# Three step streams per chunk, one table of PSUM claims, and squares of norms added in pairs

**Profile.** One profiled execution on the slowest core, in us unless ns is written; L12 is line 12 of the kernel. 1 busy time (PEld: TensorE's weight loads), 2 busy tenths in 40 slices (PEclk: granted clock), 3 DMA queues, 4 the chain that ended last, 5 costly groups with the idle time before them and its releaser, 6 DMA issues.

```text
span 1960.6 us, 30081 instructions; the slowest of 8 cores (1950.0 to 1960.6 us)
## 1 busy us (share of the span) xinstructions
PE 1733.0 (88%) x9340; PEld 811.5 (41%) x9340; DVE 1421.2 (72%) x2486; ACT 1061.5 (54%) x1730; POOL 159.2 (8%) x293
## 2 busy tenths in 40 slices
PE   3948774699699999999999999999899999999996
PEld 1733232244344444444444454344444443444442
DVE  6786658865778687776887788768886797664444
ACT  6755454654356556556466555654655565344332
POOL 0220011002200011001100110010100010000000
PEclk9869997899899999999999999999999999999998
DMA  8677875578988755466646664565547653634351
GB/s 169 183 204 151 214 247 163 150 227 228 244 202 272 240 203 191 151 210 230 227 172 215 225 220 169 176 231 207 191 132 265 205 200 145 230 117 169 129 193 65
DMA packets 84665, 380.39 MB, mean 194 GB/s; under 512 B 10272, under 2 KB 22816, under 8 KB 50080
## 3 DMA queue, kind: packets, MB, share of 16 engines
q1 hardware_dynamic: 71328, 336.78, 50.0%
q0 software_dynamic: 13184, 41.70, 11.9%
HBM read 330.99 MB, written 70.25 MB: 205 GB/s over the span
## 4 chain that ended last, share of the span: by engine, by line
PE 61%; DVE 18%; issue 8%; DMA 7%; ACT 5%; DVEq 0%; POOL 0%; SPq 0%; ACTq 0%; POOLq 0%
PE bank L509 24%; PE bank L743 11%; PE bank L490 5%; PE bank L491 4%; PE bank L670 3%; PE bank L718 3%; PE bank L373 2%; DVE R L1029 2%; DMA bf_ff2a<-ring 1%; DVE R L1019 1%; PE bank L453 1%; PE bank L558 1%; DVE xc L1053 1%; PE bank L422 1%; DMA sc_a<-ST 1%
## 5 line engine op out<-in xcount | busy, mean ns | idle before, releaser
L509 PE MATMUL bank<-h2b,ring 128*128 128x512 bf16 x1920 | 430.4, 381 | 15.2 <-ACT rl L1686 9.7
L743 PE MATMUL bank<-ffb,ring 128*128 128x512 bf16 x1536 | 339.8, 379 | 3.5 <-DVE R L1321 2.4
L509 PEld LDWEIGHTS bank<-h2b,ring 128*128 128x128 bf16 x1920 | 186.5, 98 | 242.2 <-issue 28.1
L1308 DVE TENSOR_TENSOR ffb<-rl 128x512 bf16<-128x512 f32 x256 | 171.3, 689 | 152.1 <-ACT rl L1686 150.4
L1686 ACT ACTIVATE rl<-bank 128x512 f32<-128x512 f32 x256 | 148.0, 593 | 175.8 <-PE bank L509 134.0
L743 PEld LDWEIGHTS bank<-ffb,ring 128*128 128x128 bf16 x1536 | 149.0, 98 | 182.2 <-issue 5.3
L1630 ACT ACTIVATE bb<-R,avec 128x512 bf16<-128x512 f32 x128 | 85.2, 713 | 128.7 <-DVE R L1246 128.6
L509 PE MATMUL bank<-hb,ring 128*128 128x512 bf16 x640 | 141.5, 379 | 4.5 <-ACT UG L1566 2.4
L1246 DVE SCALAR_TENSOR_TENSOR R<-R,avec,bank 128x512 f32<-128x512 f32 x128 | 92.0, 743 | 46.1 <-PE bank L509 17.0
L1771 POOL DMA_DIRECT2D U<-UG x128 | 69.4, 552 | 663.1 <-ACT UG L1559 661.2
L1649 ACT ACTIVATE P<-bank,s_max 128x256 bf16<-128x256 f32 x128 | 59.2, 472 | 90.1 <-DVE s_max L1257 90.0
(11 more groups left out here) (280 smaller groups left out, 3039.3 us busy)
## 6 DMA issues: line engine op xcount, KB each, us to landing
ring<-bf_ff1a SPq DMA_DIRECT2D x28, 1024.0 KB, 5.1
ring<-bf_ff2a SPq DMA_DIRECT2D x28, 1024.0 KB, 6.4
ring<-bf_ff1b SPq DMA_DIRECT2D x28, 1024.0 KB, 7.0
ring<-bf_ff2b SPq DMA_DIRECT2D x28, 1024.0 KB, 4.9
ring<-sc_c SPq DMA_DIRECT2D x28, 896.0 KB, 6.1
ring<-bf_in SPq DMA_DIRECT2D x21, 1024.0 KB, 8.3
xt<-xT SPq DMA_DIRECT2D x16, 1024.0 KB, 7.6
sc_z<-xt SPq DMA_DIRECT2D x8, 2048.0 KB, 12.1
```

Source lines behind the costliest of these rows:

```text
L509: ins = PE.matmul(b[:], w[:, m % 4, kt, :], rhs(kt), start=kt == 0, stop=kt == 7)
L743: ins = PE.matmul(b[:], w[:, m % 2, kt, :], ffb[:, kt, :], start=kt == 0, stop=kt == 15)
L1308: DVE.tensor_tensor(out=ffb[:, m, :], in0=rl[m % 2][:], in1=rl[m % 2][:], op=ALU.mult).then_inc(S["ffb"], 1)
```

**Starting point.**

| | before |
|---|---|
| time, median of 3 runs | 1965.52 us (1964.55 to 1966.83) |
| profiled execution, span of the slowest core | 1960.6 us (cores from 1950.0) |
| TensorE (PE) matmul busy | 1733.0 us, 88%, 9340 matmuls |
| VectorE (DVE) busy | 1421.2 us, 72% |
| ScalarE (ACT) busy | 1061.5 us, 54% |
| GpSimd (POOL) busy | 159.2 us, 8% |
| TensorE's share of the chain that ended last | 61% |
| VectorE's share of that chain | 18% |

**Computes.**

```python
h = layer_norm(x, ln_in_g, ln_in_b)                       # 16 x 2048 x 1024
z = h @ w_in                                              # 1024 -> 1536
y_s5 = s5_mixer(z[..., :512], ...)    # 32 groups, 64 complex states each, scan, GELU, GLU
y_lru = rglru_mixer(z[..., 512:1024], z[..., 1024:], ...) # conv of 4, gates, scan, gate branch
y = concatenate([rms_norm(y_s5, g_s5), rms_norm(y_lru, g_lru)], axis=-1)
h = layer_norm(ALPHA * h + y @ w_mix_out, ...)
h = layer_norm(ALPHA * h + cross_attention(h, layer_norm(mem), w_q, w_k, w_v, w_o), ...)
ff = square(relu(h @ w_ff1)) @ w_ff2                      # 1024 -> 4096 -> 1024
h = layer_norm(ALPHA * h + ff, ...)
```

**Change tried.**

- `ORDER` becomes a dictionary with a list for each engine. Empty `yield`s are dropped, many steps are split in two, and the two DMA queues get steps of their own: `w` (weight tiles) and `k` (keeping of cast weights).
- Stage `f` is split in three streams: `f` (input norm and projection), `g` (S5) and `l` (RG-LRU).
- The three groups of PSUM banks become one; `BANKS` has a digit for each claim in TensorE's order. A claim waits until the bank's previous user has read it, as before.
- For four layer norms of a chunk, VectorE adds the squares in pairs (bf16) ahead of TensorE's sum over channels. The memory's norm keeps its eight rows.
- The S5 scratch tiles `A_`, `B_`, `R_` move to the address of `hb`, the projection's input; some waits are changed with them.

```diff
-ORDER = (""" f f s s f f f ... """).split()
+ORDER = {
+    "PE": ("fssssssssssssssssssfffffsmsssffffffggggsssss..."),
+    "ACT": (...), "DVE": (...), "POOL": (...), "SP": (...),
+}
+BANKS = ("01234567012345670123456701234567012345670123456273405627...", ...)
...
-    ar.at = at_ft
+    ar.at = at_hb
     A_ = ar.new("A_", [128, 2, 4, 64], F32)
...
-    BF = Banks(bank[6:8])
-    BX = Banks(bank[3:6])
-    BY = Banks(bank[0:3])
-    def claim(banks, key, sem, value):
-        i = banks.n % len(banks.banks)
-        banks.n += 1
-        if banks.free[i] is not None:
-            PE.wait_ge(*banks.free[i])
-        banks.free[i] = (S[sem], value)
+    def claim(key, sem, value):
+        i = int(next(claims))
+        if freed[i] is not None:
+            PE.wait_ge(*freed[i])
+        freed[i] = (S[sem], value)
...
-        for i in range(8):
-            if i * ps % 8 == 0:
-                PE.wait_ge(S[f + "sq"], nsq - ps + 1 + i * ps // 8)
-            ins = PE.matmul(bq[:], ones_ln[:], sq[:, i, :], start=i == 0, stop=i == 7)
+        for i, row in enumerate(sq):
+            if i * ps % len(sq) == 0:
+                PE.wait_ge(S[f + sem], nsq - ps + 1 + i * ps // len(sq))
+            ins = PE.matmul(bq[:], ones_ln[:], row, start=i == 0, stop=i == len(sq) - 1)
...
+    def dve_pair_squares(f, sq, h, seen, out=None):
+        DVE.wait_ge(S[f + "sq"], seen)
+        rows = sq[:, 4 * h:4 * h + 4, :]
+        DVE.tensor_tensor(out=rows[:, 0:4:2, :] if out is None else out, in0=rows[:, 0:4:2, :], in1=rows[:, 1:4:2, :],
+                          op=ALU.add).then_inc(S[f + "s2"], 1)
...
     def dve_recur(n, t):
...
+        DVE.wait_ge(S["in_ev"], 12 * (n + 1))
         DVE.tensor_tensor(out=l_y32[:, t, :], in0=m_[:], in1=GG[:, t, :], op=ALU.mult).then_inc(S["r_y"], 1)
...
+    def dve_g(n):
+        DVE.wait_ge(S["in_mm"], 12 * (n + 1))
         for j in range(4):
             yield from dve_states(n, j)
...
+    def act_gates(n, t):
+        if t >= 2:
+            ACT.wait_ge(S["l_last"], q - 1)
+        elif n:
+            ACT.wait_ge(S["r_out"], 4 * n)
-                ACT.wait_ge(S["st_hl"], 4 * (n + 1))
...
+    def sp_x(n):
+        if n == 1:
+            SP.wait_ge(S["d_scb"], 32)
+            SP.wait_ge(S["kv_mm"], 16)
```

More of the change, by code:

```diff
@@ L23 @@
 PI = math.pi
+PAIRED = (0, 2, 4, 6)
 VC = {}
@@ L101, in mark @@
         return self.sem, self.value
[L104 to L115, removed]
 def build_program():
@@ L296, in vc, with in_order, of_chunks, none @@
         return vecs[:, c:c + 1]
[L301 to L310, removed]
-    BF = Banks(bank[6:8])
-    BX = Banks(bank[3:6])
-    BY = Banks(bank[0:3])
-    def claim(banks, key, sem, value):
-        i = banks.n % len(banks.banks)
-        banks.n += 1
-        if banks.free[i] is not None:
-            PE.wait_ge(*banks.free[i])
-        banks.free[i] = (S[sem], value)
-        banks.table[key] = banks.banks[i]
-        return banks.banks[i]
+    def in_order(engine, f, g, l, x, y, z, m, s, **own):
+        def of_chunks(steps):
+            return (step for n in range(NCH) for step in steps(n))
+        live = {"f": of_chunks(f), "g": of_chunks(g), "l": of_chunks(l), "x": of_chunks(x), "y": of_chunks(y), "z": of_chunks(z),
+                "m": m(), "s": s(), **{name: steps() for name, steps in own.items()}}
+        for name in ORDER[engine]:
+            assert next(live[name], "end") != "end", (engine, name)
+        for name in live:
+            assert next(live[name], "end") == "end", (engine, name)
+    def none(n=0):
+        return iter(())
+    held = {}
+    freed = [None] * 8
+    claims = iter("".join(BANKS))
+    def claim(key, sem, value):
[3 more added lines that the diff above has]
+        freed[i] = (S[sem], value)
+        held[key] = bank[i]
+        return bank[i]
     tiles = []
-    used = []
     kept = {}
@@ L399, in pe_s, with pe_setup_in @@
         for j in range(4):
[L400 to L412, removed]
+            for i in range(3):
+                pe_setup_shifts(j, i)
+                yield
+    def pe_setup_in(q):
+        b = claim(("T", q), "su_T", q + 1)
+        for half in range(2):
+            for ri in range(2):
+                c0 = 256 * half + 128 * ri
+                ins = PE.transpose(b[:, c0:c0 + 128], Gall[:, ri, q, half].rearrange("p a b -> p (a b)"), ident[:])
+        ins.then_inc(S["su_tr"], 1)
     def pe_setup_lags(i):
-        b = claim(BX, ("Z", i), "su_zd", i + 1)
+        b = claim(("Z", i), "su_zd", i + 1)
         for q8 in range(8):
@@ L424, in pe_setup_lags, with pe_setup_shifts @@
         ins.then_inc(S["su_zp"], 1)
[L426 to L434, removed]
+    def pe_setup_shifts(j, i):
+        b = claim(("W", j, i), "su_w", 3 * j + i + 1)
+        for to in range(4):
+            up = (96, 96, 128)[i] - 32 * to
+            ins = PE.matmul(b[:].rearrange("p (q s) -> p q s", q=4)[:, :, 32 * to:32 * to + 32], wide[:, up:up + 128],
+                            Zs[:, 4 * j:4 * j + 4, (1, 0, 0)[i], :], start=True, stop=True)
+        ins.then_inc(S["su_wp"], 1)
     def pe_m():
+        bm = claim("m_mean", "m_mean", 2)
+        bq = claim("m_var", "m_var", 1)
+        held["mm"], held["mq"] = bm, bq
+        stats("m_", bm, bq, m_xb, 1, 1, [m_sq[:, i, :] for i in range(8)], "sq", 2, 2)
         yield
[L439 to L446, removed]
         PE.wait_ge(S["m_aff"], 8)
@@ L479, in pe_m, with pe_two @@
                 ins.then_inc(S["ab_mm"], 1)
-                if i % 4 == 3:
+                if i % 2:
                     yield
[L482 to L487, removed]
+    def pe_two(keys, ev, n0, lhs, rhs, last, sem, n_sem, mm):
+        b0 = claim(keys[0], ev, n0 + 1)
+        b1 = claim(keys[1], ev, n0 + 2)
         for kt in range(last):
@@ L493, in pe_two, with pe_linear @@
         i1.then_inc(S[mm], 1)
-    def pe_linear(banks, key, name, rhs, mm, ev, n0, sem=None, n_sem=0):
+    def pe_linear(key, name, rhs, mm, ev, n0, sem=None, n_sem=0):
         for m in range(W32[name].shape[0] * 4):
@@ L500, in pe_linear @@
                     w = ring_take(name, 0, mm, n0 + 4)[:].rearrange("p (g kt c) -> p g kt c", g=4, kt=8)
-                    pe_two(banks, ((*key, 0), (*key, 1)), ev, n0, lambda i, kt: w[:, i, kt, :], rhs, 8, sem, n_sem, mm)
-                else:
+                    pe_two(((*key, 0), (*key, 1)), ev, n0, lambda i, kt: w[:, i, kt, :], rhs, 8, sem, n_sem, mm)
                     yield
@@ L506, in pe_linear @@
                 w = ring_take(name, m // 4, mm, n0 + m + 4)[:].rearrange("p (g kt c) -> p g kt c", g=4, kt=8)
-            b = claim(banks, (*key, m), ev, n0 + m + 1)
+            b = claim((*key, m), ev, n0 + m + 1)
             for kt in range(8):
@@ L552, in pe_states_tile, with pe_glu, pe_gates @@
         return ring_take("b", k, "st_ps", 4 * n + 2 * k + 2)[:].rearrange("p (q h r s) -> p q h r s", q=8, h=2, r=2)
[L554 to L563, removed]
-            b = claim(BF, ("lr", n, t), "l_r", 4 * n + t + 1)
-            PE.matmul(b[:], wab[:, 0, t, :], xcb[:, t, :], start=True, stop=True).then_inc(S["l_pr"], 1)
-            b = claim(BF, ("li", n, t), "l_i", 4 * n + t + 1)
-            PE.matmul(b[:], wab[:, 1, t, :], xcb[:, t, :], start=True, stop=True).then_inc(S["l_pi"], 1)
+    def pe_glu(n, w, m):
+        b = claim(("g", n, m), "sg", 4 * n + m + 1)
+        for kt in range(4):
+            ins = PE.matmul(b[:], w[:, kt, m * 128:(m + 1) * 128], U[:, kt, :], start=kt == 0, stop=kt == 3)
+        ins.then_inc(S["glu_mm"], 1)
+    def pe_gates(n, t):
+        PE.wait_ge(S["l_xcb"], 4 * n + t + 1)
+        b = claim(("lr", n, t), "l_r", 4 * n + t + 1)
+        PE.matmul(b[:], wab[:, 0, t, :], xcb[:, t, :], start=True, stop=True).then_inc(S["l_pr"], 1)
+        b = claim(("li", n, t), "l_i", 4 * n + t + 1)
+        PE.matmul(b[:], wab[:, 1, t, :], xcb[:, t, :], start=True, stop=True).then_inc(S["l_pi"], 1)
     def pe_rms(f, n, sq4):
-        b = claim(BF, (f, n), f + "var", n + 1)
+        b = claim((f, n), f + "var", n + 1)
         PE.wait_ge(S[f + "sq"], n + 1)
@@ L576, in pe_f, with pe_g @@
     def pe_f(n):
-        yield
-        yield
         if n == 0:
             PE.wait_ge(S["consts"], 1)
-        bm = claim(BF, ("nm", n), "n_mean", 2 * (n + 1))
-        bq = claim(BF, ("nq", n), "n_var", n + 1)
-        stats("n_", n, bm, bq, n_xb, 2 * (n + 1), n_sq, 2 * (n + 1), 2, 2)
+        bm = claim(("nm", n), "n_mean", 2 * (n + 1))
+        bq = claim(("nq", n), "n_var", n + 1)
+        stats("n_", bm, bq, n_xb, 2 * (n + 1), 2, [n_sq[:, i, :] for i in PAIRED], "s2", 2 * (n + 1), 2)
         yield
-        for _ in range(4):
-            yield
-        yield from pe_linear(BF, ("in", n), "in", lambda kt: hb[:, kt, :], "in_mm", "in_ev", 12 * n, "n_aff", 8 * n)
-        yield
-        yield
-        yield
+        yield from pe_linear(("in", n), "in", lambda kt: hb[:, kt, :], "in_mm", "in_ev", 12 * n, "n_aff", 8 * n)
+    def pe_g(n):
```

(343 more changed lines are left out.)

333 lines of the change are left out of this document (135 added, 198 removed).

**Predicted.** The prediction took TensorE to bound the kernel once the pipeline is full. From 1965.5 us it subtracted 25 for removed matmuls and 18 for moved steps and banks, giving 1922 us, between 1890 and 1953.

**Outcome.** The kernel now needs 2.8% less time.

The changed kernel takes 1910.76 us, median of 4 runs, against 1966.17 us for the kernel before beside it: 0.9715 of the time, 95% interval 0.9694 to 0.9737, about 56 us less. Medians here are of all executions of a kernel, but some of these, one of the four of the changed kernel among them (1978.89 us), ran with one die of the chip at a lower clock and are left out of every ratio. The profiled execution has a span of 1912.5 us on its slowest core.

A forecast was written before the change was run, and what follows sets the result against it.

The forecast's parts named there:

- Matmuls removed: Layer norms of a chunk: four rows of squares multiplied instead of eight, 128 matmuls fewer, 28.7 us of TensorE, counted as 25.
- Additions: 64 added on VectorE, at most 78 us over the run; VectorE stays behind TensorE, under 1.5 us exposed at the end.
- Moved steps and banks: Separate step orders and any free PSUM bank act on TensorE's 136 and 41 us of waits before 1000 us: 18 us gained.
- The way to the other side: Last 960 us: late VectorE against fixed bank order triples TensorE's waits, 74 us more, time 1996 us; chance of slower 0.09.

**Why the prediction was right on the whole and wrong in its terms.**

The prediction was 1922 us, between 1890 and 1953; measured were 1910.8. Direction and range held. The sum did not: it took 25 us for the matmuls removed with their additions and 18 us for the moved steps and banks, where the runs give 0 and 56. That its total of 43 us came near 56 is in part luck, as a term too large by 25 us made up for one too small by 38 us.

**Main cause.** The gain of 56 us comes from the PSUM banks and the order of the steps, and the banks alone bring the larger part. With all eight banks in one pool, and every step where it was, the kernel before went from a ratio of 1 to 0.9799 (0.9754 to 0.9845), some 39 us of the 56. The five largest groups of waits of TensorE for a bank whose last result was still being read, 34 us on one core from 450 to 1900 us, were gone. The step lists, the three streams and the separate weight steps bring the remaining 17 us on top of the pool (the changed kernel without the pairing: 0.9717, interval 0.9699 to 0.9734); by the two intervals it is 7 to 26 us. How they split between lists and streams was not tried, and the lists were not measured on the old groups of banks, so what they would bring without the pool stays open.

**Matmuls removed: counted 25 us, measured about 8 us alone and 0 with their additions.** The forecast took half of the matmuls over squares off TensorE and counted their length as time won. The step that failed is "28.7 us of TensorE, nearly all on its busy engine; I count 25". The length was right: 65536 columns went, 27.3 us at 2.4 GHz. But with all eight rows multiplied again and no additions the changed kernel took 1909.47 us against 1910.76 us. Two things ate the term. First, its matmuls were not worth their length. With the additions kept and each added row multiplied twice, which puts the 128 matmuls back, the kernel took 1917.14 us, by its ratio only 8 us more. Comparing these two traces, medians of 8 cores, the kernel with fewer matmuls has 14 us more idle time on TensorE (178 against 164) and loses 8 us more to the lower clock (87 against 79, each stretch weighted by the missing share of the clock; on cores 4 to 7 alone 82 against 75). Together that is 22 of the 27 us. My reading is that an engine that is 95% busy in a stretch still ends its waits when VectorE, ScalarE or a transfer is done, and that there less work only means a longer wait. Second, the additions cost about 7.5 us, as the kernel with both the additions and all matmuls was slower by that than the one with the matmuls alone.

**Additions: "VectorE stays behind TensorE", and only the end exposed.** The forecast put their cost at nothing but the last one. I bounded one by an f32 row at 1.218 us; it took 0.685. (The bound of 8 us in 200 us is 4% of the time, not the 5% that I wrote.) The Trainium skill, "VectorE: DVE Perf Modes", section "The perf-mode tier table", lists `tensor_tensor` on bf16 in SBUF at twice the speed of f32; 0.685 against 1.218 us for the same 128x1024 elements is a factor of 1.8, which agrees roughly. So the busy time was smaller than feared and the cost larger, because a sum in mid-chain makes TensorE wait for its place in VectorE's program: 14.7 us in 6 waits in the changed kernel. In the kernel before, with the additions put into existing steps, it was 83.5 us in 29 waits, and the time rose by 64 us (a ratio of 1.0326). The forecast had no term for that latency.

**Moved steps and banks: estimated 18 us, measured 56.** The forecast counted a gain from the new order of steps and from banks open to every stage. It looked for it where TensorE idled most, in the first 1000 us, and took a tenth of the idle time there. It had the mechanism, "any free PSUM bank can serve any stream", but priced it by the share of idle time and not by whose release ended the waits. The waits for readers of banks are under 2 us long each and sit in the full stretch that the forecast called bound by TensorE. They looked small against 136 idle us in the first 400, and they were half of what TensorE idled from 450 to 1900 us (34 of 70 us on one core).

**The way to the other side** in the forecast was a VectorE that delivers late, with TensorE's idle time of 23 us from 1000 to 1600 us tripling. It rose to 32 us. The sign was right: in that stretch the changed kernel idles more than the kernel before, at a clock of 0.97 instead of 1.00. The waits there are fewer and longer. Here is one such wait of the changed kernel on its slowest core, in three windows of 10 us (length, PE, PEld, DVE, ACT, POOL, PEclk, DMA, GB/s):

```profile
1236.00:1246.00 10.00, 10.00 (x48) 4.57 (x47) 7.77 (x12) 5.33 (x8) 8.13 (x15) 1.00 1.00 301
1246.00:1256.00 10.00, 4.96 (x15) 1.71 (x14) 1.99 (x3) 3.77 (x7) 0.00 (x0) 0.72 0.40 121
1256.00:1266.00 10.00, 10.00 (x45) 4.41 (x44) 6.48 (x11) 7.87 (x10) 0.00 (x0) 0.94 0.31 97
```

TensorE stands idle for 5.0 us from 1246.9 us, until a transfer lands that rearranges a tile for the S5 part (POOL issued 15 of its 16 parts in the first window). From 1250.3 us the granted clock is at half, 1.2 of 2.4 GHz, for 6.8 us. After 500 us this core had twelve idle gaps of 2.9 to 5.4 us, and each was followed by such a stretch, 3.4 to 10.2 us long (the last two gaps by one together); the kernel before had two such gaps on its slowest core. The Trainium skill, "TensorE: Matmul & The Clock Gate", section "What's actually happening", says that the throttled state is the default and activity releases it; the trace agrees, as the clock halved while TensorE was idle and was full again from 1257.1 us, after it had resumed at 1251.9 us. What the new order wins while the pipeline fills it pays back in part here.

**What to carry to other kernels.**

Read an in-order engine's idle time by what ends each wait. Many waits of under 2 us for the reader of a buffer were here a sign of buffers split too finely among the stages, and one pool with a table of claims took them away without moving any work: 39 us of 1966. Add up all waits afterwards, since others grow in their place: here 34 us of them went and the sum fell by 19 us. Work taken off an engine that is 96% busy need not be worth its length (8 of 28 us here); ask first which waits would just grow, and test the removal with the replacement's cost kept. A short instruction put into the middle of a chain can cost the wait until its engine reaches it, which was up to 11.7 us for an addition of 0.684 us.

**What the runs showed of the hardware.**

A halved clock of TensorE followed single idle gaps of 2.9 to 5.4 us in an otherwise full stretch of the changed kernel. Of two gaps of 2.2 us, the one at 859.9 us was followed by no lower clock, the one at 1589.3 us by 6.8 us at half. From 1000 to 1600 us the kernel before idled 23 us on its slowest core, with no gap over 2 us, and kept a clock of 1.00; the changed kernel idled 32 us there, with six gaps of 2.2 to 5.4 us, and ran 34 us at half. So idle time in long pieces cost more than its own length here; the same idle time in short and in long pieces was not compared.
